# Both forget-weight scalings of V on GpSimd in a hybrid encoder block on eight cores

### What does this kernel compute?

```python
c = jnp.cumsum(jax.nn.log_sigmoid(f_logit), axis=1)
s = jnp.einsum('bhtd,bshd->bhts', qi, k) * scale
s = s + ci[..., :, None] - c[:, :, None, :]
s = jnp.where(kpos[None, :] <= qpos[:, None], s, -jnp.inf)
out = jnp.einsum('bhts,bshd->bthd', softmax(s), v)
...
a = causal_depthwise_conv3(h @ w_up) + b_conv
g, val = jnp.split(a, 2, axis=-1)
x = x + (silu(g) * val) @ w_down
```

### Which lines change?

VectorE's function `values` goes, and with it its waits for the V chunk and for a free buffer. GpSimd's function makes both products, `VP[0]` first and `VP[1]` behind it, after the same waits. TensorE still waits for both before it uses a chunk.

```diff
@@ vector_engine @@
-            def values(n):
-                s0, i, hp, kb = st.chunks[n]
-                m = 4 * i + hp
-                v.wait_ge(s_wg, m + 1)
-                v.wait_ge(s_v[n % NVR], 16 * (n // NVR + 1))
-                if n >= NPR:
-                    v.wait_ge(s_pv, st.chunks[n - NPR][0] + 4)
-                v.tensor_tensor(out=VP[0][n % NPR][:, :].rearrange("p (b c) -> p b c", b=8), in0=VR[n % NVR][:, :].rearrange("p (b c) -> p b c", b=8),
-                                in1=WG[m % 2][:, 0, kb:kb + 4, :].rearrange("p b e -> p (b e)").unsqueeze(2).to_broadcast([128, 8, 65]),
-                                op=ALU.mult).then_inc(s_vp[0], 1)
...
-                if s + V_AHEAD in st.chunk_at:
-                    values(st.chunk_at[s + V_AHEAD])
@@ gpsimd_engine @@
                 if n >= NPR:
                     p.wait_ge(s_pv, st.chunks[n - NPR][0] + 4)
-                p.tensor_tensor(out=VP[1][n % NPR][:, :].rearrange("p (b c) -> p b c", b=8), in0=VR[n % NVR][:, :].rearrange("p (b c) -> p b c", b=8),
-                                in1=WG[m % 2][:, 1, kb:kb + 4, :].rearrange("p b e -> p (b e)").unsqueeze(2).to_broadcast([128, 8, 65]),
-                                op=ALU.mult).then_inc(s_vp[1], 1)
+                for r in range(2):
+                    p.tensor_tensor(out=VP[r][n % NPR][:, :].rearrange("p (b c) -> p b c", b=8), in0=VR[n % NVR][:, :].rearrange("p (b c) -> p b c", b=8),
+                                    in1=WG[m % 2][:, r, kb:kb + 4, :].rearrange("p b e -> p (b e)").unsqueeze(2).to_broadcast([128, 8, 65]),
+                                    op=ALU.mult).then_inc(s_vp[r], 1)
```

### What did one profiled run look like?

How to read it: one execution, slowest core, us unless ns; L and a number is a source line. 1 busy time by engine, 2 the same in 40 slices (tenths; PEclk the granted TensorE clock), 3 DMA queues, 4 the chain that set the end, 5 groups by cost and what they waited for, 6 DMA issues and landing times.

```text
span 2675.5 us, 66194 instructions; the slowest of 8 cores (2664.5 to 2675.5 us)
## 1 busy us (share of the span) xinstructions
PE 2342.8 (88%) x21262; PEld 1125.4 (42%) x21262; DVE 1838.8 (69%) x3386; ACT 1835.2 (69%) x2444; POOL 667.5 (25%) x674
## 2 busy tenths in 40 slices
PE   4899999976878898889898988999999989898986
PEld 2444444444444444444444444444444444444432
DVE  5777777743368836983797389639945993698495
ACT  3566666523667777777887778778877887786361
POOL 1000000001212223432343244225422442242151
PEclk9999999976789999999999999999999999999998
DMA  9899998557234323432443144315322632352230
GB/s 279 224 244 257 261 258 272 180 191 243 84 96 139 107 84 122 148 107 78 130 157 120 52 145 157 106 47 194 126 94 67 188 120 80 104 163 93 83 105 32
DMA packets 233838, 383.86 MB, mean 143 GB/s; under 512 B 18704, under 2 KB 181008, under 8 KB 230304
## 3 DMA queue, kind: packets, MB, share of 16 engines
q1 hardware_dynamic: 233216, 379.04, 45.9%
q10 hardware_dynamic: 288, 0.59, 0.1%
HBM read 318.09 MB, written 61.47 MB: 142 GB/s over the span
## 4 chain that ended last, share of the span: by engine, by line
PE 52%; issue 17%; DVE 15%; ACT 12%; DMA 1%; DVEq 1%; SPq 1%; ACTq 0%; POOL 0%; POOLq 0%; PEldq 0%
PE PS L1648 10%; PE PS L1638 9%; PE PS L1533 8%; PE PS L1553 7%; PE PS L1377 6%; ACT PT L861 6%; PE PS L1596 4%; PE PS L1382 3%; DVE Y L1203 3%; DVE Y L1198 3%; ACT DUMP L630 1%; ACT AG L835 1%; DMA XA<-x 1%; PE PS L1538 1%; PE PS L1362 1%
## 5 line engine op out<-in xcount | busy, mean ns | idle before, releaser
L861 ACT ACTIVATE PT<-PS 128x1024 bf16<-128x1024 f32 (+3 forms) x1152 | 1077.4, 985 | 304.1 <-PE PS L1533 251.5
L1638 PE MATMUL PS<-HT,WR 128*128 128x512 bf16 x2816 | 736.3, 386 | 39.7 <-ACT AG L835 24.0
L1313 POOL TENSOR_TENSOR VP<-VR,WG 128x520 bf16<-128x520 bf16 x288 | 404.0, 1403 | 1313.1 <-PE PS L1553 749.2
L1553 PEld LDWEIGHTS PS<-VP,PT 128*128 128x128 bf16 x8832 | 391.2, 100 | 368.2 <-issue 247.3
L1553 PE MATMUL PS<-VP,PT 128*128 128x65 bf16 x8832 | 474.1, 197 | 16.8 <-DVE OB L1127 16.8
L1533 PE MATMUL PS<-QR,KR 64*128 64x512 bf16 (+2 forms) x2304 | 366.5, 387 | 97.3 <-ACT PT L861 94.6
L1648 PE MATMUL PS<-WD,ACTT 128*128 128x512 bf16 x1408 | 353.5, 381 | 15.9 <-POOL ACTT L1338 14.9
L1328 POOL COPY AG<-AHALO 128x2 f32<-128x2 f32 x352 | 221.6, 638 | 541.0 <-DVE Y L1203 239.0
L1109 DVE TENSOR_TENSOR VP<-VR,WG 128x520 bf16<-128x520 bf16 x288 | 209.7, 730 | 181.3 <-PE PS L1553 179.4
L1638 PEld LDWEIGHTS PS<-HT,WR 128*128 128x128 bf16 x2816 | 233.3, 99 | 235.4 <-issue 67.7
L1164 DVE TENSOR_TENSOR X<-X,PS 128x512 f32<-128x512 f32 (+1 forms) x130 | 89.3, 687 | 281.5 <-PE PS L1648 179.9
(11 more groups left out here) (173 smaller groups left out, 2015.8 us busy)
## 6 DMA issues: line engine op xcount, KB each, us to landing
WR<-wusc SPq DMA_DIRECT2D x176, 512.0 KB, 4.0
VR<-vsc SPq DMA_DIRECT2D x288, 130.0 KB, 3.2
KR<-ksc SPq DMA_DIRECT2D x288, 128.0 KB, 3.2
XA<-x SPq DMA_DIRECT2D x15, 2048.0 KB, 13.3
WST<-w_up SPq DMA_DIRECT2D x44, 512.0 KB, 8.4
WR<-wosc SPq DMA_DIRECT2D x16, 1024.0 KB, 4.8
X<-x SPq DMA_DIRECT2D x8, 2048.0 KB, 10.1
out<-X SPq DMA_DIRECT2D x32, 512.0 KB, 5.8
```

Source lines behind the costliest of these rows:

```text
L861: a.activation(out=PT[s % NPT][:, :, d * 128:512], in_=sc[:, :, d * 128:512], func=AF.Exp).then_inc(s_exp, 1)
L1313: p.tensor_tensor(out=VP[1][n % NPR][:, :].rearrange("p (b c) -> p b c", b=8), in0=VR[n % NVR][:, :].rearrange("p (b c) -> p b c", b=8), i ...
L1553: r = pe.matmul(PSUM[:, o:o + 65], lhsT=PT[s % NPT][:, e, q * 128:(q + 1) * 128], rhs=VP[q // 2][n % NPR][:, (kb % 4) * VW + 65 * e:(kb % ...
L1638: r = pe.matmul(b, lhsT=WR[:, q % 4, k * 256 + y * 128:k * 256 + (y + 1) * 128], rhs=HT[:, k, :], start=(k == 0), stop=(k == 7))
```

### How long did it take before?

| | |
|---|---|
| time, median of 3 runs | 2689.18 us (2685.99 to 2691.36) |
| profiled execution: time, span | 2677.01 us, 2675.5 us |
| spans of the 8 cores | 2664.5 to 2675.5 us |
| TensorE matmuls busy | 2342.8 us (88%) |
| VectorE busy | 1838.8 us (69%) |
| ScalarE busy | 1835.2 us (69%) |
| GpSimd busy | 667.5 us (25%) |
| L1109, VectorE's scaling of V | 288 ops, 209.7 us, mean 730 ns |
| L1313, GpSimd's scaling of V | 288 ops, 404.0 us, mean 1403 ns |
| chain that ended last | PE 52%, issue 17%, DVE 15%, ACT 12% |

### Faster or slower?

Change in run time: +1.6%.

The kernel after takes 2730.64 us against 2687.59 us before (medians of four runs each). The ratio is 1.0158 with a 95% interval of 1.0129 to 1.0187: 43 us slower.

What follows compares the result with a forecast made beforehand. VectorE and TensorE were taken as both near their limit in up-projection phases; minus 0.61 plus 0.75 us per chunk over about 133 chunks gives about 19 us, less where TensorE sets the pace: 2697 us, range 2668 to 2722.

Steps and rivals of the forecast that it cites:

- VectorE sets the pace in the up-projection phases: Up-projection phases beside attention: VectorE busy 38.79 and 38.87 of 40 us, TensorE 35.81 and 37.45, so only there the change matters.
- a further GpSimd multiply holds VectorE up for about 0.75 us: Up-projection phases: a second GpSimd multiply probably loses VectorE as much as the first, about 0.75 us per chunk.
- 133 chunks at 0.75 us: Seven up-projection phases beside attention, 19 chunks each, about 133 in all, each losing about 0.75 us to the added multiply.
- the term of the removal: Up-projection phases: taking the multiply from VectorE counts as minus 0.61 us per chunk.
- 0.61 us is what comes free: VectorE in up-projection phases: the removed op lasts 0.69 us, but the next starts 0.61 us after it, so 0.61 is freed.
- the discount: Up-projection phases: the loss of about 19 us holds if VectorE sets the pace throughout, and is less where TensorE does.
- The sum of about 19 us: Up-projection phases beside attention: minus 0.61 plus 0.75 gives plus 0.14 us per chunk, over about 133 chunks.
- the halo copies would be felt a little: Tiny halo copies come 1.4 us later behind the second multiply; slack about 3 us, so only a few are felt.
- The strongest way to the other side: GpSimd multiply costs under 0.45 us on average, VectorE gains 0.2 per chunk, kernel near 2663 us; faster by over 0.2%: 0.28.
- The averages of 0.80 to 0.82 us: Over 120 us of an up-projection phase VectorE's ops average only 0.80 to 0.82 us against 0.70.

### Why the prediction had the direction right and the size wrong

The main cause of the 43 us is the added GpSimd multiply, one of 128x520 elements for each chunk of V (4 key blocks): it holds up VectorE's ops while it runs. Adding it to the unchanged kernel cost about 104 us (ratio 1.0389); adding it where VectorE had no multiply cost about 100 (2627.4 and 2633.4 us without it, 2730.6 with it). Taking VectorE's multiply away, with nothing added, brought only 52 to 58 us (from 2685.5 for the kernel before in the same set of runs to 2627.4 and 2633.4).

- That VectorE sets the pace in the up-projection phases was right. Removing 0.69 us ops from it made the kernel 2% faster, though TensorE was busy for 90 to 94% of such stretches.
- That a further GpSimd multiply holds VectorE up for about 0.75 us was right where the two meet. Beside both multiplies the pair of tensor_scalar ops took 2.47 us, against 1.73 beside one and 1.00 undisturbed. That the whole term came out right, 133 chunks at 0.75 us making 100 us where about 100 to 104 were measured, is partly luck: the up-projection phases hold 165 chunks, so the kernel lost some 0.6 us for each of them (100 / 165). Over all 288 chunks VectorE's busy time rose by 0.47 us for each added multiply (1629.3 to 1765.2 us).
- It is the large multiply itself that costs, and not GpSimd's longer turn. Three copies of 128x2 elements in its place, which held GpSimd for 1.28 us per chunk in an up-projection phase, left the kernel at 2623.0 us. The Trainium skill, page "SBUF — State Buffer", section "Who interferes with whom", says that VectorE and GpSimd share a pair of ports to SBUF (on-chip memory) as an exclusive lock: VectorE ops with two inputs there, and tensor_scalar in a 2-port mode, are blocked while a GpSimd op that reads there has the pair, and the other way round. The trace agrees: a scalar_tensor_tensor of 0.74 us takes 1.54 beside a multiply, a tensor_scalar takes 1.27 in place of 0.53, and two GpSimd multiplies took 2.54 us where one alone takes 1.05. VectorE's addition of PSUM to X, with one input in SBUF, has a mean of 687 ns in both kernels; at 1510.01 us of the kernel before one took 0.69 us beside a multiply that ran from 1509.40 to 1510.45. That the tensor_scalar ops run in a 2-port mode no run shows; shown is only that they are held up.
- The step that failed first is the term of the removal, "0.61 us is what comes free". The forecast counted it in full, 133 x 0.61 = 81 us; it measured 52 to 58, and over 165 chunks that is only about a third of a microsecond for each. In the steady rhythm only 0.23 us came free, because VectorE's multiply sat in front of the gate's silu step, where VectorE otherwise waits for ScalarE's tanh. With the multiply taken away and nothing added, VectorE's idle time before that step rose from 54.3 to 120.5 us; after the change it is 94.2 us, 0.29 in each pair of the steady rhythm. With the silu step moved back by one op the pair took 6.36 us instead of 6.63. The same move helped the kernel before by 24 us too, so the share of this wait in the kernel's time isn't settled, only its place in the rhythm.
- The step that failed second is the discount. The sum of about 19 us was cut to 8 with "less where TensorE does". The added multiply kept its full 100 us, and only the gain came out smaller than counted. With the measured terms the sum is 42 to 48 us (100 less 58 or 52).
- The count of 133 was too low as well: 19 chunks came from a stretch of 120 us that ended 29 us behind its phase, and the phases last 121 to 172 us. With 165 chunks the same two prices give 124 - 101 = 23 us, so the count does not explain the miss.
- That the halo copies would be felt a little, being 1.4 us later, was not confirmed: a delay of 1.28 us per chunk cost nothing, and VectorE's idle time for them stayed at about 5 us.
- The strongest way to the other side, a mean cost of under 0.45 us per multiply and a time near 2663 us, did not come. The averages of 0.80 to 0.82 us on which it stood mix a few ops at 1.54 with many at 0.74, and leave out the tensor_scalar ops, whose mean rose most but for the silu step's, from 661 to 792 ns. A mean of 0.47 us over all multiplies is indeed close to its 0.45; but the multiplies that meet VectorE's taps cost more, and there the time is lost.

### What carries over to other kernels?

Before moving work from VectorE to an idle GpSimd, count what each large GpSimd op does to the VectorE ops that run beside it: here an op of 0.61 us was exchanged for one that held VectorE up for about 0.75 in the phases that count. GpSimd's idle share (75% before) says nothing of this; the spread of VectorE's op times (0.74 and 1.54 us for the same op) does. And look at what the removed op stood in front of: an op that fills a wait gives back only what exceeds the wait (0.23 of 0.61 us here).

### What had not been expected of the hardware

GpSimd ops that move little don't disturb in this way: 864 extra copies of 128x2 elements, 343 ns each on average and 261.1 us in all, left the kernel at 2623.0 us, while 288 multiplies of 128x520 cost about 100 us. The copies are held up themselves: their median is 184 ns, their mean in an up-projection phase 467. The hold-ups also fell into a rhythm: in the stretch of the kernel after shown above both multiplies met the same pair of tensor_scalar ops in pair after pair (2.47 us each time). Elsewhere they met other ops: over the whole kernel the median of a tensor_scalar op is still 542 ns.
